# A deeper ring for gathered expert rows, paid for with a reload of half the query weights

### What is the reference?

```python
def peer_ffn(hn, w_peer_q, sub_keys1, sub_keys2, expert_u, expert_v):
    t = hn.reshape(b * L, d)
    q = (t @ w_peer_q).reshape(T, PEER_HEADS, 2, PEER_HALF)
    s1 = jnp.einsum('thd,hkd->thk', q[:, :, 0], sub_keys1)
    s2 = jnp.einsum('thd,hkd->thk', q[:, :, 1], sub_keys2)
    v1, i1 = lax.top_k(s1, PEER_TOPK)
    v2, i2 = lax.top_k(s2, PEER_TOPK)
    cand = (v1[..., :, None] + v2[..., None, :]).reshape(T, PEER_HEADS, PEER_TOPK * PEER_TOPK)
    sc, pos = lax.top_k(cand, PEER_TOPK)          # 16 experts for each token and head
    eidx = jnp.take_along_axis(cidx, pos, axis=-1).reshape(T, PEER_HEADS * PEER_TOPK)
    gates = jax.nn.softmax(sc, axis=-1)
    def block(args):
        xt, e, g = args
        act = jax.nn.gelu(jnp.einsum('nkd,nd->nk', expert_u[e], xt), approximate=False)
        return jnp.einsum('nk,nkd->nd', g * act, expert_v[e])
```

### Which lines change?

RING goes from 6 to 8. The u ring takes blocks 0 and 1, the v ring blocks 4 and 5. Block 5 therefore no longer holds query weights: tile 0's second half is loaded into block 4, and tile 1's queries get both halves by a load into blocks 2 and 3, which is 2 MB more in the course of the rows. The small tensors of tile 0 (`mixT`, `hn2T`) move from block 1 to block 5. The first gather no longer starts after the first four heads' queries, but waits until all 8 heads' scores of tile 0 are there, since queries, keys and weights of tile 0 lie in blocks that the ring writes early.

```diff
-RING = 6
+RING = 8
...
-        mixT_of = [late(1, 2, [KD, P]), at(63, [KD, P])]
-        hn2T_of = [late(1, 3, [KD, P]), at(12, [KD, P])]
+        mixT_of = [late(5, 2, [KD, P]), at(63, [KD, P])]
+        hn2T_of = [late(5, 3, [KD, P]), at(12, [KD, P])]
...
-        uring = [blk(s // 4, [4, D])[:, s % 4, :] for s in range(RING)]
-        vring = [blk((4, 1)[s // 4], [4, D])[:, s % 4 + s // 4 * 2, :] for s in range(RING)]
+        uring = [blk((0, 1)[s // 4], [4, D])[:, s % 4, :] for s in range(RING)]
+        vring = [blk((4, 5)[s // 4], [4, D])[:, s % 4, :] for s in range(RING)]
...
             sp_q.wait_ge(S("proj_made"), STEP_END[4])
             sp_q.dma_start(blk(0, [KD, W_COLS]), block_of(w_peer_q, 0)).then_inc(S("w_pq_loaded"), 16)
+            sp_q.dma_start(blk(4, [KD, W_COLS]), block_of(w_peer_q, W_COLS)).then_inc(S("w_pq_loaded"), 16)
             sp_q.wait_ge(S("proj_made"), len(PJ))
-            sp_q.dma_start(blk(5, [KD, W_COLS]), block_of(w_peer_q, W_COLS)).then_inc(S("w_pq_loaded"), 16)
             sp_q.dma_start(keyT_of[0], keys).then_inc(S("keys_loaded"), 16)
 
 
             sp_q.wait_ge(S("mix_made"), 2)
-            sp_q.dma_start(blk(2, [KD, W_COLS]), block_of(w_peer_q, 0)).then_inc(S("w_pq_loaded"), 16)
+            for i in range(2):
+                sp_q.dma_start(blk(2 + i, [KD, W_COLS]), block_of(w_peer_q, i * W_COLS)).then_inc(S("w_pq_loaded"), 16)
             sp_q.dma_start(keyT_of[1], keys).then_inc(S("keys_loaded"), 16)
...
-            pool.wait_ge(S("pq_made"), HEADS // 2)
+            pool.wait_ge(S("score_ready"), HEADS)
             for u in range(UNITS):
                 pool.wait_ge(S("uidx_ready"), u + 1)
                 for k in range(TOPK):
-                    if (u, k) == (0, 4):
-                        pool.wait_ge(S("score_ready"), HEADS)
                     gather(u, k)
...
             def queries(t, c, ks=range(KD)):
                 if c == 0 and 0 in ks:
                     pe.wait_ge(S("hn2T_ready"), 2 * t + 2)
-                    pe.wait_ge(S("w_pq_loaded"), 16 * t + 32)
+                    pe.wait_ge(S("w_pq_loaded"), 32 * t + 32)
...
-                b = 5 if c >= 4 else 2 * t
+                b = (0, 4)[c // 4] if t == 0 else 2 + c // 4
```

### What does the profiler show before the change?

How to read it: one execution, slowest core, us unless ns; L and a number is a source line. 1 busy time by engine, 2 the same in 40 slices (tenths; PEclk the granted TensorE clock), 3 DMA queues, 4 the chain that set the end, 5 groups by cost and what they waited for, 6 DMA issues and landing times.

```text
span 1230.1 us, 12854 instructions
## 1 busy us (share of the span) xinstructions
PE 1034.5 (84%) x4168; PEld 623.6 (51%) x4168; DVE 714.2 (58%) x1582; ACT 557.4 (45%) x1335; POOL 502.3 (41%) x555
## 2 busy tenths in 40 slices
PE   4989987799989968996568777777759987999996
PEld 4767647345433324542123222222229844998995
DVE  5332324887776665585466666665566664744743
ACT  5343342777444434353354443446353622634532
POOL 1000102766777767775476777776720000000000
PEclk9988798999999989998899999999989987999999
DMA  9422121999999999999999999999931341455420
GB/s 354 181 69 69 69 86 64 404 367 391 395 407 409 409 405 409 409 409 398 405 409 404 409 410 409 409 409 393 410 134 64 122 165 61 139 204 204 166 109 35
DMA packets 105390, 343.67 MB, mean 279 GB/s; under 512 B 10112, under 2 KB 10128, under 8 KB 105200
## 3 DMA queue, kind: packets, MB, share of 16 engines
q0 software_dynamic: 73856, 268.73, 55.3%
q1 hardware_dynamic: 31472, 74.17, 16.5%
HBM read 341.82 MB, written 1.05 MB: 279 GB/s over the span
## 4 chain that ended last, share of the span: by engine, by line
PE 46%; DMA 24%; POOL 12%; DVE 7%; ACT 6%; issue 6%; SPq 0%; POOLq 0%; DVEq 0%; ACTq 0%
DMA wblk<-in_expert_u,small 21%; PE banks L1696 12%; PE banks L1925 8%; PE banks L1681 8%; PE banks L2066 8%; POOL wblk L537 7%; POOL wblk L531 5%; PE banks L1952 3%; PE banks L2023 2%; DVE wblk L1336 2%; DMA wblk<-in_expert_v,small 2%; PE banks L1848 1%; PE banks L1831 1%; ACT L783 1%; ACT area L788 1%
## 5 line engine op out<-in xcount | busy, mean ns | idle before, releaser
L1925 PE MATMUL banks<-wblk,area 128*128 128x512 f32 x1024 | 512.0, 631 | 129.0 <-ACT area L788 120.0
L1336 DVE SCALAR_TENSOR_TENSOR wblk<-wblk,banks 128x1024 f32<-128x1024 f32 x256 | 312.4, 1220 | 237.4 <-DMA wblk<-in_expert_u,small 237.1
L1925 PEld LDWEIGHTS banks<-wblk,area 128*128 128x128 f32 x1024 | 183.2, 195 | 412.9 <-ACT area L788 256.2
L537 POOL DMA_INDIRECT wblk<-in_expert_v,small x256 | 241.9, 945 | 126.2 <-PE banks L1925 67.7
L531 POOL DMA_INDIRECT wblk<-in_expert_u,small x256 | 243.1, 950 | 117.6 <-issue 65.5
L783 ACT ACTIVATE small<-small 128x1 f32<-128x1 f32 x256 | 51.6, 202 | 330.1 <-DVE wblk L1336 329.5
L788 ACT ACTIVATE area<-ident,small 128x128 f32<-128x128 f32 x256 | 102.9, 402 | 8.4
L2066 PE MATMUL banks<-area_r 128*128 128x256 f32 x512 | 94.9, 288 | 2.2 <-DVE area_r L1586 2.2
L1696 PE MATMUL banks<-wblk_r,area_r 128*128 128x512 f32 x384 | 87.8, 389 | 0.0
L2066 PEld LDWEIGHTS banks<-area_r 128*128 128x128 f32 x512 | 82.2, 197 | 2.8 <-DVE area_r L1586 2.6
L1696 PEld LDWEIGHTS banks<-wblk_r,area_r 128*128 128x128 f32 x384 | 71.8, 188 | 14.7
(11 more groups left out here) (298 smaller groups left out, 1290.5 us busy)
## 6 DMA issues: line engine op xcount, KB each, us to landing
wblk<-in_w_ff SPq DMA_DIRECT2D x16, 2048.0 KB, 8.5
wblk<-in_w_in SPq DMA_DIRECT2D x8, 2048.0 KB, 12.3
wblk<-in_w_out SPq DMA_DIRECT2D x4, 2048.0 KB, 8.1
wblk<-in_w_peer_q SPq DMA_DIRECT2D x3, 2048.0 KB, 8.0
wblk<-in_expert_u,small POOLq DMA_INDIRECT x256, 10.2
wblk<-in_expert_v,small POOLq DMA_INDIRECT x256, 10.1
area<-in_w_in SPq DMA_DIRECT2D x1, 3072.0 KB, 51.6
row<-in_rows SPq DMA_DIRECT2D x1, 2564.0 KB, 21.4
```

The source lines that it names most:

```text
L537: nc.gpsimd.indirect_dma_start(out=vring[r % RING], out_offset=None, in_=expert_v, in_offset=bass.IndirectOffsetOnAxis(ap=uidx[:, u % 3, k ...
L1336: nc.vector.scalar_tensor_tensor(out=uring[r % RING], in0=uring[r % RING], scalar=1.0, in1=dot_banks(u // HEADS)[:, :], op0=ALU.mult, op1= ...
L1925: ins = nc.tensor.matmul(pairs[t][:, 512 * half:512 * half + 512], diag_of[t][:, r % DIAGS, :], vring[r % RING][:, 512 * half:512 * half + ...
```

### What were the times without the change?

| what | value |
| --- | --- |
| time, median of 3 runs | 1231.51 us (1230.56 to 1231.97) |
| profiled execution: its time / its span | 1231.97 us / 1230.1 us |
| busy share of the span: PE, DVE, ACT, POOL | 84%, 58%, 45%, 41% |
| gathers (q0): bytes, share of 16 DMA engines over the span | 268.73 MB, 55.3% |
| direct transfers (q1): bytes, share | 74.17 MB, 16.5% |
| 207 to 227 us: DMA share, GB/s | 0.89, 329 |
| 227 to 246 us: DMA share, GB/s | 1.03, 411 |
| 820 to 880 us: DMA share, GB/s | 1.01, 401 |
| 880 to 910 us: DMA share, GB/s | 0.76, 299 |
| v gathers of GpSimd (L537) waiting for TensorE's rows | 67.7 us in 76 waits |
| first and last start of a row's matmul (L1925) | 215.0 us, 907.9 us |

### What happened to the run time?

The edit cost 0.57% of the run time.

The changed kernel takes 1240.09 us in the median of seven runs (1237.08 to 1242.85), beside 1233.17 us for the kernel before in the same comparison (1230.56 to 1235.2): the ratio is 1.0057, with a 95% interval of 1.0043 to 1.0072. In a second comparison on another occasion it was 1.0045 (1.0028 to 1.0062). The change makes the kernel slower by 5.5 to 7 us.

What follows compares the result with a forecast made beforehand. The prediction took the DMA engines to set the pace from 207 to 910 us, except 246 to 338 us, where TensorE is full. It summed +3.6 + 5.1 - 4.5 - 1.2 = +3.0 us to 1234.5 us, range 1229.5 to 1239 us.

Steps and rivals of the forecast that it cites:

- The cost side: Before and during the row gathers: a later gather start, +3.6 us, and 2.1 MB more through a full path, +5.1 us.
- the gathers start 3.6 us later: At the first gather: waiting for tile 0's last scores shifts rows, dots and the mixing tied to row numbers, +3.6 us.
- That one idea for more: From a follow-up's forecast: the pause halves TensorE's clock for some 10 us, 5 us or more; no chance given.
- The second cost: In the row gathers: 2.1 MB more pass an already full DMA path, at 409 GB/s +5.1 us.
- The fear that the two reloads would come too late for the queries: Before tile 1's first query: two loads take about 40 us; if late, TensorE would stand for a few us.
- the credit for the deeper ring: In the row gathers: transfers run two rows further ahead of TensorE, -4.5 us, and small dips further on, -1.2 us.
- The first part: From 246 to 338 us, where TensorE is full: of 5.5 us lost there, the deeper ring takes 4.5 us back.
- The second part: In small dips in the transfers after 338 us: the deeper ring takes 1.2 us back.
- The sign: Whole kernel: slower by 3.0 us, with chances of 0.53 for slower, 0.34 for the same and 0.13 for faster.

### Why the prediction missed: the ring's gain was read from the mean rate of the DMA engines

The prediction gave 1234.5 us, 3.0 us more than the kernel before, in a range of 1229.5 to 1239 us; the changed kernel took 1240.09 us. Of the 5.6 us between, 1.7 lie in the kernel before, whose median was 1231.51 us of three runs when the prediction was made and 1233.17 us of seven beside the changed kernel. The rest is the change, 5.5 to 7 us instead of 3.0. Below, a row counts as landed with the last part of its v gather, and "rows 8 to 56" is the time from the landing of row 8 to that of row 56.

The cost side held. The prediction had the gathers start 3.6 us later, since they wait for all scores of tile 0, and all rows shift with them. In the trace the first gather went from 3.62 us ahead of the last score to 0.29 us behind it, 3.9 us. With only the early start put back into the changed kernel, the time fell from 1.0057 (1.0045 in a second comparison) of the kernel before to 1.0015, and with only the late start put into the kernel before it rose to 1.0045 (1.0027 to 1.0062). These put the start at 3.7 to 5.5 us; the traces explain 3.9 of them, and whether there is more stays open. That one idea for more, TensorE at half its clock (a granted clock of 0.50 from 214 to 226 us, after it had stood idle since 210 us; the kernel before shows 0.57 from 214 to 218 us and 1.00 behind), cost nothing that the rows show: with a ring of 6, rows 8 to 56 took 127.0 and 128.5 us with the late start and 127.0 and 128.2 us with the early one. The executions also differ by some microseconds before the first gather: the last scores of tile 0 were out at 209.9 us in one profile and at 213.0 us in another, with the same work ahead of them.

The second cost was 2.1 MB more of query weights through DMA engines that were already full, +5.1 us. With one reload less the rows beside it, 80 to 104, took 68.9 us instead of 74.4, and the changed kernel was down to 1.0005 of the kernel before; with one more in the kernel before they took 73.6 instead of 68.2 us. That is 5.5 and 5.4 us, or 4.7 us against the other profile with a ring of 6 and one reload (68.9 us). The Trainium skill says in "DMA: Bandwidth & Descriptors", under "Issuing engines are not separate DMA queues", that transfers started by different engines run on the same 16 DMA engines and interleave; the trace agrees, with 5.4 us of row time lost to a transfer that SyncE issues and only TensorE waits for. The fear that the two reloads would come too late for the queries was rightly set aside: the second had landed at 465.9 us, and the first query matmul of tile 1 ran at 486.8 us.

The step that failed is the credit for the deeper ring. The prediction took the dips in the transfer rate as time that two more buffers would give back: 4.5 us while TensorE sets the pace, and 1.2 us in small dips later, 5.7 in all. The first part held: rows 8 to 56 took 127.0 to 128.5 us in the four kernels with a ring of 6 (mean 127.7) and 123.2 to 124.1 us in the four profiles with a ring of 8 (mean 123.5), a gain of 4.2 us. The second part had the wrong sign. The late dips did vanish (640 to 700 us went from 406 to 409 GB/s, 820 to 880 us from 401 to 409), those to 404 and 407 between 520 and 640 us did not, and the rows came no sooner: from row 104 to 255 the landings took 410.4 us in the mean with a ring of 6 and 410.9 with 8, from 56 to 80 it was 61.8 and 62.0 us, and beside two reloads, from 80 to 104, 73.6 and 74.5 us. That is 0.5 + 0.2 + 0.9 = 1.6 us given back (the 0.2 is within the spread of the profiles), and the ring is worth 4.2 - 1.6 = 2.6 us, less than half of what it was credited with. This is a mean: over all rows, single pairs of profiles give 1.0 to 2.6 us with two reloads and 3.8 to 3.9 us with one, all below 5.7. The kernels as wholes say the same: with the ring alone put back to 6 the changed kernel ran at 1.0067 of the kernel before, beside 1.0057 and 1.0045 with 8, so the ring was worth 1.2 to 2.7 us, though the interval (1.0043 to 1.0092) is too wide to rest on.

The reason is what a GB/s figure is: a mean over 16 DMA engines. A gather has landed when the last of its 16 parts has. With the ring alone put back to 6, the rate fell to 395 GB/s between 820 and 880 us, and from row 224 to 236 the first parts came only every 2.79 us; but the last parts came every 2.53 us, no slower than the 2.56 us of the ring of 8 at 409 GB/s. So that dip held no row back, and filling it brought no row forward. In the changed kernel the parts of one gather land 9.2 us apart by row 255, in the kernel before 4.3 us. The reading that fits this is that the engines that are ahead use the two more buffers to run further ahead, while one that is behind sets the rows. The end fits it too: GpSimd's last u gather went out 0.9 us later than before (895.24 against 894.32 us) but landed 13.8 us after that instead of 9.9, while the rate trickled out at 105, 53 and 37 GB/s. The longer time to landing is no sign of it by itself: its median went from 10.2 to 14.8 us, and two more rows in flight at 2.56 us each are 5.1 us. The Trainium skill says in "DMA: Bandwidth & Descriptors", under "Why a DMA increments its semaphore by 16 and not by 1", that the DMA engines finish independently and that only the full 16 means that all data have landed; the trace agrees, with 16 landing events to a gather and the 9.2 us between the first and the last. Which DMA engine is behind, and why, isn't shown: the trace doesn't tell the engines apart.

The main cause of the measured 5.5 to 7 us: +3.9 us for the later start and about +5 us for the second reload (4.7 to 5.5 by rows 80 to 104), against a ring that gives back 2.6 us: 3.9 + 5.1 - 2.6 = 6.4 us. The two profiles of the changed kernel add up to a little less: their rows 0 to 255 took 693.2 and 693.9 us instead of 691.9, which with the 3.9 us of the start is 5.2 and 5.9 us. The forecast of 3.0 us was short by what the ring was over-credited, 5.7 - 2.6 = 3.1 us, and by 0.3 us of the start. The sign was right because both costs were.

### What carries over to other kernels?

When DMA engines limit a stage, don't count a dip in mean GB/s as time to be won: ask whether the last landing of each transfer would come sooner, and take only dips in which another engine is the limit. In this kernel a deeper ring buys its extra depth once, here two rows or 4.2 us for a stretch in which TensorE was slower, and pays in later landings; what it displaces (a block that held weights, an early start) is paid in full where the stage is full. Put the first use of a new ring in buffers that are free early: with the v ring begun in the other block, the same ring of 8 kept its early start, and the kernel ran at 1.0015 of the kernel before instead of 1.0057 or 1.0045.

### What did the runs show that was not expected?

The 16 parts of a gather drift apart while the transfers run without a pause: under the ring of 8 the first and last parts of a row's v gather landed 2.0 us apart at row 16, 4.0 at row 104, 7.0 at row 184 and 9.2 at row 255. In the kernel before, with a ring of 6, they were 2.3, 2.7, 4.7 and 4.3 us apart. In the kernels with a ring of 6 the distance shrinks where the rate dips: from 6.6 us at row 224 to 3.4 at row 236 in the changed kernel with a ring of 6 (395 GB/s from 820 to 880 us), and from 5.1 us at row 152 to 2.0 at row 164 in the kernel before with the late start (397 GB/s from 640 to 700 us). This fits a drift that the depth of the ring caps, with the DMA engines that reach the cap standing idle for a while. No run tested the cap by itself.
